# A fused decoder block on eight cores: Silu on ScalarE, the queries' norm moved to the previous head's end, VectorE's convolution taps placed slot by slot, five gate buffers, no product with a zero state

**Profile.** One profiled execution on the slowest core, in us unless ns is written; L12 is line 12 of the kernel. 1 busy time (PEld: TensorE's weight loads), 2 busy tenths in 40 slices (PEclk: granted clock), 3 DMA queues, 4 the chain that ended last, 5 costly groups with the idle time before them and its releaser, 6 DMA issues. The chain is left out here.

```text
span 905.4 us, 14288 instructions; the slowest of 8 cores (899.7 to 905.4 us)
## 1 busy us (share of the span) xinstructions
PE 832.2 (92%) x5424; PEld 698.1 (77%) x5424; DVE 522.4 (58%) x1142; ACT 416.1 (46%) x902; POOL 263.9 (29%) x230
## 2 busy tenths in 40 slices
PE   5869998999999899989989999998989899999997
PEld 3538777876878687777868777776868799999996
DVE  6355557467464755755575565558442322398886
ACT  6326543754464366447345644744563220232323
POOL 3522233133221413323142323214210000156553
PEclk9998999999999999999999999999998999999999
DMA  8302111220211032131103113110206838799993
GB/s 244 133 24 94 33 27 34 89 54 24 94 29 30 25 96 48 32 94 30 30 24 94 35 47 70 37 47 1 71 10 185 265 110 265 252 306 321 311 320 115
DMA packets 41555, 93.93 MB, mean 104 GB/s; under 512 B 21776, under 2 KB 24080, under 8 KB 35728
## 3 DMA queue, kind: packets, MB, share of 16 engines
q1 hardware_dynamic: 41488, 93.02, 33.9%
HBM read 91.43 MB, written 1.57 MB: 103 GB/s over the span
## 5 line engine op out<-in xcount | busy, mean ns | idle before, releaser
L332 PE MATMUL psum<-n_hi,w_hi 128*128 128x512 f32 x512 | 230.3, 450 | 15.0 <-DVE n_lo L1293 11.2
L332 PE MATMUL psum<-n_lo,w_hi 128*128 128x512 f32 x512 | 204.2, 399 | 0.0
L332 PE MATMUL psum<-n_hi,w_lo 128*128 128x512 f32 x512 | 204.0, 398 | 0.0
L332 PEld LDWEIGHTS psum<-n_hi,w_hi 128*128 128x128 f32 x512 | 98.3, 192 | 32.1 <-issue 16.7
L277 POOL TENSOR_TENSOR w_lo<-w_raw,w_hi 128x1024 fp32r<-128x1024 f32 x31 | 77.6, 2503 | 147.7 <-ACT w_hi L271 147.7
L332 PEld LDWEIGHTS psum<-n_hi,w_lo 128*128 128x128 f32 x512 | 97.4, 190 | 24.0
L332 PEld LDWEIGHTS psum<-n_lo,w_hi 128*128 128x128 f32 x512 | 98.5, 192 | 14.3 <-issue 2.6
L297 PE MATMUL psum<-n_own,wo 128*128 128x130 f32 (+1 forms) x640 | 83.5, 281 | 9.1 <-PEq L1009 4.8
L297 PEld LDWEIGHTS psum<-n_own,wo 128*128 128x128 f32 x640 | 78.5, 196 | 10.3 <-issue 5.8
L1506 PEld LDWEIGHTS psum<-scratch,ring 128*128 128x128 f32 x704 | 81.8, 191 | 2.0 <-issue 0.5
L1506 PE MATMUL psum<-scratch,ring 128*128 128x130 f32 x704 | 82.2, 275 | 0.3 <-DVE scratch L1652 0.3
(11 more groups left out here) (263 smaller groups left out, 1553.2 us busy)
## 6 DMA issues: line engine op xcount, KB each, us to landing
ring<-w_tail SPq DMA_DIRECT2D x45, 1024.0 KB, 7.3
wo<-w_own SPq DMA_DIRECT2D x40, 512.0 KB, 5.9
w_raw<-w_frame SPq DMA_DIRECT2D x32, 512.0 KB, 3.9
scratch<-x_t SPq DMA_DIRECT2D x16, 256.0 KB, 9.0
blocks_out<-scratch SPq DMA_DIRECT2D x64, 8.0 KB, 1.5
scratch<-blocks_in SPq DMA_DIRECT2D x64, 8.0 KB, 2.1
x_own<-x_t SPq DMA_DIRECT2D x1, 520.0 KB, 13.4
scratch<-blocks_out SPq DMA_DIRECT2D x8, 64.0 KB, 2.2
```

The lines of the kernel that those rows point to most:

```text
L332: mm = pe.matmul(gemm_bank[half], w[U % 2][:, k, :], a[:, k, halves(half)], start=(k == 0 and j == 0), stop=(k == KB - 1 and j == 2))
```

**Timings so far.**

| | us |
|---|---|
| time, median of 3 (lowest, highest) | 907.91 (906.87, 939.23) |
| the profiled execution's own time | 907.17 |
| its span on the slowest core (all cores: 899.7 to 905.4) | 905.4 |
| TensorE matmul busy | 832.2 |
| TensorE weight load busy | 698.1 |
| VectorE busy | 522.4 |
| ScalarE busy | 416.1 |
| GpSimd busy | 263.9 |

**Reference program.**

```python
n1 = rmsnorm(x, norm1_w)
dn_qkv, dn_a, dn_b, dn_gate, sb_qkv, gate_logits = split(n1 @ w_in)
dq, dk, dv = split(silu(causal_dwconv(dn_qkv, dn_conv_w)))     # 4 taps
dq, dk = l2norm(dq), l2norm(dk)                                # per head
o_dn = rmsnorm(gated_delta_rule(dq, dk, dv, g, beta), dn_norm_w) * silu(dn_gate)
# delta rule, per head and chunk, S starts as zeros:
#   v_new = u - w @ S ;  o = (q * exp(g)) @ S + a @ v_new ;  S = S * exp(g_last) + (k * exp(g_last - g)).T @ v_new
o_sb = stick_breaking_attention(sq, sk, sv)
mixed = sigmoid(gate_dn) * (o_dn @ w_proj_dn) + sigmoid(gate_sb) * (o_sb @ w_proj_sb)
x = x + mixed @ w_out
n2 = rmsnorm(x, norm2_w)
gate, up = split(causal_dwconv(n2 @ ffn_w_up, ffn_conv_w))     # 3 taps
x = x + (silu(gate) * up) @ ffn_w_down
return rmsnorm(x, norm_f_w)
```

**Modification.** The slots keep their number and the projections' parts theirs; parts, taps and small steps trade places.

- The Silus of keys, values, queries and output gate, before a Sigmoid on ScalarE and a multiplication on GpSimd, become one Silu on ScalarE, in place; the buffers `sig` and `sig_o` go.
- The turned queries, their sum of squares and its logarithm move from slots 1 and 2 of their own head to slots 38 to 43 of the head before; the logarithm stands beside that of the output's norm.
- The queries', gate's and attention queries' own projections come before the last six parts of the values' projection. The convolution taps of keys and values, before in the slots right behind each half, stand in a table of slots; the values' last taps run in slots 42, 43 and 0 of the next table.
- Chunk one (n = 0) makes no product with S: its right side is `vb` itself, S is a copy of the first update, and the memset of S goes.
- The merge gates' weights go through five buffers (three of `wo`, two of `w_raw`) in place of three, and the last head's columns of the inverse are fetched in the tail's block.
- The attention's scans, the turned shares, the slices' totals and the level masks on GpSimd move by some slots.

The diff, cut to its core:

```diff
+    v = frame(DN_V)
+    return (frame(SB_K) + frame(DN_K) + v[:10]
+            + [(DN_Q, None, None), (DN_G, None, None), (SB_Q, None, None)] + v[10:] + frame(SB_V))
...
-TURN_SLOT = 32
-ROWS_SLOT = TURN_SLOT + 4
+TURN_SLOT = 31
+ROWS_SLOT = 36
+Q_TURN_SLOT = 38
+V_TURN_SLOT = 7
 PART_SLOT = [t for t, parts in enumerate(PARTS_IN_SLOT) for _ in range(parts)]
 HALF_DONE = {(u, half): t for (u, half, k), t in zip(PARTS, PART_SLOT) if k == 7}
 OWN_DONE = {u: t for (u, half, k), t in zip(PARTS, PART_SLOT) if half is None}
-CONV_START = {(u, half): HALF_DONE[u, half] + 1 for u in (DN_V, DN_K) for half in (0, 1)}
-Q_CONV = max(OWN_DONE[DN_Q] + 1, CONV_START[DN_V, 1] + DN_TAPS)
+TAP_SLOTS = {(DN_K, 0): (12, 13, 14, 15), (DN_K, 1): (16, 17, 18, 19),
+             (DN_V, 0): (30, 34, 42, 43), (DN_V, 1): (33, 43, SLOTS, SLOTS)}
+Q_TAPS = (25, 28, 30, 30)
+READ_SLOTS = {(SB_V, 0): 42, (SB_V, 1): 43}
+K_SILU, QG_SILU, V_SILU = 28, 31, 3
...
-E_PE = numbered(["k0", "k1", "gk0", "gk1", "kk0", "kk1"])
-E_ACT = numbered(["sqk", "lnk", "rk", "eD"])
-E_DVE = numbered(["gk", "gc", "nb", "D0", "D1", "L0", "L1", "pairs"]
+E_PE = numbered(["k0", "k1", "gk0", "gk1", "kk0", "kk1", "q"])
+E_ACT = numbered(["sqk", "lnk", "eD", "rk", "sqq", "lnq"])
+E_DVE = numbered(["gk", "gc", "D0", "D1", "L0", "L1", "nb", "gq", "pairs"]
                  + [f"{name}{size}" for size in SIZES for name in ("am", "as", "bm", "bs")])
...
-SILUS = numbered(["k0", "k1", "v0", "v1", "q", "g"])
-CONVS = numbered([f"{name}{j}" for name in ("k0", "k1", "v0", "v1") for j in range(DN_TAPS)])
+SILUS = numbered(["k0", "k1", "q", "g", "v0", "v1"])
+CONVS = numbered([f"{name}{j}" for name in ("k0", "k1") for j in range(DN_TAPS)]
+                 + ["v00", "v10", "v01", "v02", "v03", "v11", "v12", "v13"])
...
+        gate_weights = wo + w_raw
+        def gate_landed(g):
+            i, used = g % GATE_RING, g // GATE_RING + 1
+            if i < OWN_RING:
+                return own_landed[i], 16 * (FIRST_GATE // OWN_RING + used)
+            return gate_in[i - OWN_RING], 16 * used
+        def load_gate(sp, g):
+            if g < OWN_RING:
+                sp.wait_ge(own_done, FIRST_GATE + g - OWN_RING + 1)
+            elif g < GATE_RING:
+                sp.wait_ge(hi_split, BIG_UNITS * HEADS)
+                sp.wait_ge(lo_split, BIG_UNITS * HEADS)
+            else:
+                sp.wait_ge(own_done, FIRST_GATE + g - GATE_RING + 1)
+            sp.dma_start(gate_weights[g % GATE_RING][:, :, :], w_own[FIRST_GATE + g]).then_inc(gate_landed(g)[0], 16)
...
-        def act_project(act, h, t):
-            for (u, half), done in HALF_DONE.items():
-                if u in CONVOLVED and t == done + 5:
-                    y, name, _ = CONVOLVED[u]
-                    act.wait_ge(conv_taps, step(h, CONVS, f"{name}{half}3"))
-                    if h or u == DN_V or half:
-                        act.wait_ge(silus, silus_before(h, name, half))
-                    act.activation(sig[:, halves(half)], y[:, halves(half)], ACT.Sigmoid).then_inc(sigmoids, 1)
-            for u, done in OWN_DONE.items():
-                O = own_unit(h, u)
-                if u == DN_Q and t == Q_CONV + 4:
-                    act.wait_ge(q_taps, DN_TAPS * (h + 1))
-                    if h:
-                        act.wait_ge(silus, step(h - 1, SILUS, "g"))
-                    act.activation(sig_o[:, :], nq[:, O0:2 * P], ACT.Sigmoid).then_inc(sigmoids, 1)
-                if u == DN_G and t == G_SIG:
-                    act.wait_ge(own_read, O + 1)
-                    act.wait_ge(silus, step(h, SILUS, "q"))
-                    act.activation(sig_o[:, :], ng[h % 2][:, :], ACT.Sigmoid).then_inc(sigmoids, 1)
-        G_SIG = max(OWN_DONE[DN_G] + 2, Q_CONV + 5)
-        def silus_before(h, name, half):
-            if name == "v":
-                return step(h, SILUS, f"k{half}")
-            return step(h - 1, SILUS, f"v{half}") if h else 0
+        def act_silus(act, h, t):
+            if t == K_SILU:
+                for half in (0, 1):
+                    act.wait_ge(conv_taps, step(h, CONVS, f"k{half}3"))
+                    act.activation(nk[:, halves(half)], nk[:, halves(half)], ACT.Silu).then_inc(silus, 1)
+            if t == QG_SILU:
+                act.wait_ge(q_taps, DN_TAPS * (h + 1))
+                act.activation(nq[:, O0:2 * P], nq[:, O0:2 * P], ACT.Silu).then_inc(silus, 1)
+                act.wait_ge(own_read, own_unit(h, DN_G) + 1)
+                act.activation(ng[h % 2][:, :], ng[h % 2][:, :], ACT.Silu).then_inc(silus, 1)
+        def act_value_silus(act, h, t):
+            if t == V_SILU:
+                for half in (0, 1):
+                    act.wait_ge(conv_taps, step(h, CONVS, f"v{half}3"))
+                    act.activation(nv[:, halves(half)], nv[:, halves(half)], ACT.Silu).then_inc(silus, 1)
...
-                if t != done + 1 or head is None:
+                slot = TAP_SLOTS[u, half][0] if u in CONVOLVED else READ_SLOTS.get((u, half), done + 1)
+                if t != slot or head is None:
...
-            for (u, half), first in CONV_START.items():
+            if h < HEADS:
+                for j in range(1, DN_TAPS):
+                    if t == Q_TAPS[j]:
+                        v.wait_ge(own_read, own_unit(h, DN_Q) + 1)
+                        conv_tap(v, nq[:, O0:2 * P], pre_q[:, DN_TAPS - 1 - j:DN_TAPS - 1 - j + OWN], cwt[:, h, 0, :],
+                                 j, q_taps, DN_TAPS * h + j + 1)
+        def vec_convolve(v, h, t):
+            for (u, half), slots in TAP_SLOTS.items():
                 y, name, row = CONVOLVED[u]
-                j = t - first
-                if not 1 <= j < DN_TAPS or h == HEADS:
-                    continue
-                if j == 1:
-                    v.wait_ge(gemm_read, 2 * unit(h, u) + half + 1)
-                at = DN_TAPS - 1 - j + half * HALF
-                conv_tap(v, y[:, halves(half)], pre[:, at:at + HALF], cwt[:, h, row, :], j, conv_taps,
-                         step(h, CONVS, f"{name}{half}{j}"))
...
+            if t == Q_TURN_SLOT:
+                pe.wait_ge(silus, step(h, SILUS, "q"))
+                if h:
+                    pe.wait_ge(delta_vec, step(h - 1, D_DVE, "at"))
...
+            if t == Q_TURN_SLOT:
+                for q in (0, 1):
+                    tr = pe.transpose(dbank[0][:, chunk(2 + q)], nq[:, chunk(q)], identf[:, :])
+                tr.then_inc(early_products, 1)
...
             if t == 1:
-                pe.wait_ge(silus, step(h, SILUS, "g"))
                 if h:
-                    pe.wait_ge(delta_vec, step(h - 1, D_DVE, "no"))
                     pe.wait_ge(delta_act, step(h - 1, D_ACT, "lno"))
-                for q in (0, 1):
-                    tr = pe.transpose(dbank[0][:, chunk(q)], nq[:, chunk(q)], identf[:, :])
-                tr.then_inc(delta_products, 1)
-            if t == 5:
-                pe.wait_ge(delta_vec, step(h, D_DVE, "gq"))
+                pe.wait_ge(early_vec, step(h, E_DVE, "gq"))
                 as_rows(dbank[1], rows[:, 0, :], (TB - 2, TB - 1), delta_products)
-            if t == 6:
+            if t == V_TURN_SLOT:
...
-            if part == 0:
-                pe.wait_ge(delta_vec, step(h, D_DVE, f"s{n - 1}" if n else "s_init"))
+            if part == 0 and n:
+                pe.wait_ge(delta_vec, step(h, D_DVE, f"s{n - 1}"))
                 pe.matmul(dbank[1][:, chunk(0)], ck[:, chunk(n)], S[:, :], start=True,
                           stop=True).then_inc(delta_products, 1)
             if part == 1:
-                pe.wait_ge(delta_vec, step(h, D_DVE, f"r{n}"))
+                pe.wait_ge(delta_vec, step(h, D_DVE, f"r{n}" if n else f"Y{LEVELS - 1}"))
                 if n == 0:
                     pe.wait_ge(delta_act, step(h, D_ACT, f"K{LEVELS - 1}"))
-                pe.matmul(dbank[1][:, chunk(1)], Y[:, chunk(n)], rr[:, :], start=True,
+                pe.matmul(dbank[1][:, chunk(1)], Y[:, chunk(n)], rr[:, :] if n else vb[:, chunk(0)], start=True,
                           stop=True).then_inc(delta_products, 1)
             if part == 2:
                 pe.wait_ge(delta_act, step(h, D_ACT, f"vn{n}"))
+                if n == TB - 1 and h < HEADS - 1:
...
+            if t == Q_TURN_SLOT + 2:
+                act.wait_ge(early_products, step(h, E_PE, "q"))
+                if h:
+                    act.wait_ge(delta_vec, step(h - 1, D_DVE, "cq"))
+                for n in (0, 1):
+                    last = act.activation(eg[:, chunk(n)], dbank[0][:, chunk(2 + n)], ACT.Square,
+                                          accum_out=sums[:, 0, n:n + 1])
+                last.then_inc(early_act, 1)
+            if t == NORM_SLOT:
+                act.wait_ge(early_act, step(h, E_ACT, "sqq"))
+                act.activation(logs[:, 0, 0:2], sums[:, 0, 0:2], ACT.Ln, bias=eps_q[:, :],
+                               scale=float(P)).then_inc(early_act, 1)
...
-            if t == TURN_SLOT + 1:
```

(115 more changed lines are left out.)

64 lines of the change are left out of this document (27 added, 37 removed).

**Predicted.** TensorE was taken to bound the kernel, its matmuls busy 832.2 us of a 905.4 us span. The terms 8 + 7 + 3 + 3 + 3 - 3 = 21 us gave a forecast of 887 us, range 874 to 900 us.

**Outcome.** Faster: a run takes 3.2% less time than it did.

| | before | after |
|---|---|---|
| time, median of 4 (lowest, highest), us | 907.39 (906.23, 939.23) | 877.92 (877.05, 878.53) |
| ratio after to before, 95% interval | | 0.9679 (0.966, 0.9698) |
| span of the profiled core, us | 905.4 | 876.7 |
| TensorE busy / idle in it, us | 832.2 / 73.2 | 822.3 / 54.4 |
| median span of the cores at full clock, us | 900.6 | 872.8 |

What follows compares the result with a forecast made beforehand.

Steps and rivals of the forecast that it cites:

- Silu in one step is by itself worth little: Silu on ScalarE, no GpSimd step: worth little by itself, as neither engine is near its limit; no time given.
- The waits for S: Product with S in the recurrence, 14 waits for VectorE, 14.2 us: spreading taps, scans and totals takes off 7 us.
- The waits for vnew: TensorE's waits for vnew (L583), 3.7 us: left as they are, no gain counted.
- The queries' norm: Rows at each head's start, eight waits, 9.5 us: doing that work beside the previous head's output norm takes off 8 us.
- Slices' totals: Attention's turned halo (L884) waits 4.9 us on the totals' chain: a slot more between them takes off 3 us.
- Chunk one's product: Chunk one's product with S dropped: eight of 64 products are 3.3 us, of which 3 are counted.
- Gate buffers: Gate weights (L297) wait 3.9 us for their transfers: five buffers take 3 us off.
- New waits: Values' taps at the head's boundary ahead of the triangle's solve, and ScalarE's steps in new order: 3 us lost.

**Why the prediction was right, and where its steps were wrong.**

The forecast was 887 us, faster by 21 us, from gaps of TensorE that the change closes. Measured were 877.92 us against 907.39 (0.9679, interval 0.966 to 0.9698), 29.5 us. The frame was right: TensorE bounds both kernels, its idle time fell from 73.2 to 54.4 us and its busy time by 9.9. The main cause of the outcome is that TensorE no longer waits for VectorE and ScalarE among the eight chunks of the recurrence. From the attention's scores to the output's norm a head took 44.68 us and takes 41.21; the rest of the head went only from 35.95 to 35.59. The waits there for the state S (14.2 us), for the totals of the attention's slices (4.9) and for vnew, the new values of a chunk (3.7), are all gone: 22.8 us, about 3.3 in each of seven heads, and the dropped product of chunk one is 0.5 more. A second part, which the forecast did not name, is the start of the tail's program: the last head got 6.7 us shorter on the profiled cores, the six before it 23.4 together. How all this came about was mostly not as forecast.

1. **"Silu in one step is by itself worth little": wrong, it was the step that failed most.** It looked at how busy ScalarE (46%) and GpSimd (29%) are and not at what runs beside them. With the multiplications of the Silus on GpSimd left out of the old kernel, and nothing moved, key taps on VectorE fell from 1055 to 773 ns, the waits for S from 14.2 to 3.3 us, and the time by 1.5% (ratio 0.9847). With the real Silu on ScalarE alone, behind the attention's Sigmoids, the cores at full clock took 886.7 us against 900.6, half of the whole gain. It is what runs beside VectorE's unbroken stretch up to the second update of S that counts: this took 8.80 us, and 7.30 without the multiplications. Left in the old slots between those Sigmoids the same Silu gained 1.9 us only: 118 table loads of 1.28 us in place of 90, and a new wait of 12.9 us for ScalarE.

2. **The waits for S, counted at half (7 us) by spreading scans, totals and taps: under-sized, and by the wrong means.** All 14.2 us went. But with the scans and totals moved alone they stayed (14.5 us) and the time did too (1.0016). Either of two other things takes most of them: GpSimd's multiplications gone (3.3 us left), or the values' reading and taps moved away from the slots right behind their halves (22 to 25 and 33 to 36). With these put back into the changed kernel the waits returned with 8.9 us, and the time between first and last instruction was 4.0 us longer; with GpSimd's work put back they did not return, though key taps took 1036 ns, and it cost nothing. That it was the values' reading and first tap in slot 22 that held S is read from the timeline and not shown by itself, as the run moved all of the values' taps. The waits for vnew, which the forecast left as they are, went too (3.7 us); they stayed at 3.7 us in all five variants of the old kernel.

3. **The queries' norm, 8 us, the largest term: wrong.** The wait left that place, but with it taken out of the old kernel the time fell to a ratio of 0.9988 (0.997 to 1.0006). TensorE came to the next product earlier and waited 8.4 us there for VectorE's reading of the attention's keys, behind the triangle's solve. The changed kernel shows the same: 4.6 us of that wait, and 12.1 us for rows in all, of which 7.4 are in the first head and the rest is the keys' rows.

4. **Slices' totals, 3 us: not shown by itself.** The 4.9 us are gone from the changed kernel, but moving the attention's steps alone turned them into 7.1 us for ScalarE.

5. **Chunk one's product, 3 us: right in size.** Put back into the changed kernel, with the clearing of S and VectorE's two steps around it, it made the span 3.2 us longer and a head 0.48 us by the median.

6. **Gate buffers, 3 us: the waits for weights went (3.9 us), but a step that the forecast gave no number weighed more.** The last head's inverse is now fetched in the tail's program. Before, all engines entered that program only behind the issue of these fetches: TensorE waited 4.8 us, and its next 36 products took 6.60 us at a granted clock of 0.62. Now it waits 0.8 us, and the same products take 4.25 us at a clock of 1.00. In return TensorE waits 6.3 us for the inverse, and the 4.66 us behind that run at 0.58. From the last head's output norm to the first gate product it took 18.6 us and takes 13.7, and from there to the merge 57.1 and 55.3, 6.7 us together. No run put back the buffers or the fetch alone, so how these two share the 6.7 us is not shown.

7. **New waits, 3 us: under-sized.** Keys' rows (8.2 us), the keys' reading (4.6), turned values (1.4) and the inverse (6.4) are 20.6 us of waits that were not there before. They stand against 36.3 us that went from six waits (S 14.2, totals 4.9, weights 3.9, vnew 3.7, the queries' rows 9.5 down to 3.9 in the first head, and 4.0 at the tail's start), a net of 15.7 us of the 18.8 by which TensorE's idle time fell.

The sum came within its range because misses had opposite signs, which is luck: the queries' norm brought less than counted and the new waits were larger, while the Silus, counted as nearly nothing, and the start of the tail's program, not counted at all, brought much.

Of the 27.8 us between the spans at full clock, the Silus alone on the old kernel bring 13.9. Some 3.3 of them lie ahead of the first head's end (175.5 us before, 172.2 with them, 176.7 after the whole change, medians of the cores), where the whole change gains nothing; in the six heads that follow they bring 10.4 of 23.2. Taken from the new kernel, the values' slots cost 4.0 and chunk one's product 3.2. The last head got 6.7 us shorter. The parts are not independent (values' taps and GpSimd's work put back together cost 8.2 us, apart 4.0 and nothing), so that these come near the whole proves nothing of each one's share.

**What to carry to other kernels.**

An engine's share of busy time says what it could still do, not what it costs its neighbours. Compare the duration of the same instruction in different places (0.72 and 1.80 us here) and look at what runs beside the slow ones; then leave that work out once and see what it was worth. A wait in an in-order program is only worth its length if the next wait behind it is not for the same late engine, and a new function on ScalarE belongs beside others of its table, or behind the stretch in which TensorE waits for it. Measure the first and the last head apart from those between: here the last one alone held 6.7 us that the median of six does not show.

**What was not expected of the hardware.**

- A tap of 128x512 on VectorE took 0.72 us alone and 1.80 beside a GpSimd multiplication of the same size and the start of the next GpSimd instruction; the pair of scans took 3.22 us beside two GpSimd multiplications and 2.45 beside one. Over the whole kernel: 1055 ns a key tap with the Silus' multiplications and 773 without.
- A change between Silu and Sigmoid on ScalarE cost 1.28 us each way, twice the Silu of 128x512 itself (0.63 us).
- Behind a wait of 4.8 us TensorE's granted clock was 0.62 for the next 6.6 us, and 36 products took 6.60 us; behind a wait of 0.8 us the same 36 took 4.25 us at a clock of 1.00.
